# Attention in half query blocks with paired score steps, and another pair of first groups, in a hybrid encoder block

## The diff under test

Attention works on half a query block (256 queries) of one head and two key blocks per step, so each score matmul has 256 columns or fewer. The scores of two steps are one unit on TensorE, into banks 0-1 and 6-7; the accumulator is two banks (2-3); other matmuls have banks 4 and 5, and 6 and 7 while no scores hold them. The two maps are no longer copied out of PSUM: ScalarE scales the second map and VectorE adds the first, both reading the accumulator. There are four buffers of exponentials for three.

The pair of first groups is the first group of each sequence instead of the first two of one. Keys and values of the second sequence's first group go to HBM and come back before that sequence goes on; the halos and states of the convolutions and the scan exist once per sequence. The identity is made by GpSimd and not loaded, and the first tile of x is the first transfer. Priorities come from a new table (`PLAN`), and the scheduler's model holds GpSimd and VectorE apart in operations marked `lk` and has other costs.

```diff
-        groups = [(sq, g) for sq in range(nseq) for g in range(NG)]
+        groups = [(sq, 0) for sq in range(nseq)] + [(sq, g) for sq in range(nseq) for g in range(1, NG)]
+        kblock = lambda gi, i: gi if gi < NP else i
...
+            if e == "pe" and (n.tag == "qk") != rows64:
+                rows64 = not rows64
+                hold += 0.1
...
         def stage_B(gi):
-            for h in range(4):
-                acc = [VT(P_ps, cls="acc") for _ in range(3)]
-                for js in [(j,) for j in range(d + 1)] + [(d + 1, d + 3), (d + 2,)]:
-                    s = VT(P_ps, n=2, cls="qk2" if gi in (0, 1) else "qk")
...
+            steps = [(h, lo, (j, j + 1)) for h in range(4) for lo in (0, 2) for j in range(0, d + lo + 1, 2)]
...
+            def scores(part):
+                plan_ = [(h, lo, VT(P_ps, n=2, cls=cls)) + pieces_of(lo, js) for (h, lo, js), cls in zip(part, ("qk", "qkb"))]
+                def qk(e):
+                    for h, lo, s, pieces, N in plan_:
                         for j, i0, n0, n in pieces:
                             for c in range(2):
                                 last = e.matmul(psum[:, s.s + c, n0:n0 + n],
-                                                rhs=q_()[c * 64:(c + 1) * 64, h, i0 * 128:G], start=True, stop=True)
+                                                rhs=q_()[c * 64:(c + 1) * 64, h, i0 * 128:i0 * 128 + n], start=True, stop=True)
...
+            def half(lo, acc, dt):
+                D_(0.15, lambda e: e.reciprocal(out=smv("rs").rearrange("p (c t) -> p c t", c=2)[:, :, lo:lo + 2],
+                                                in_=psum[:, acc.s:acc.s + 2, 128:259:130]), [acc], [b_rs])
+                D_(0.15, lambda e: e.tensor_scalar(out=rs(1), in0=rs(1), scalar1=smv("neglam"), scalar2=None, op0=ALU.mult),
+                   [b_sm["neglam"]], [b_rs])
...
+                op("act", 2 * act_us(128, ptr=1), scaled, reads=[acc, b_rs], writes=[dt], tag="an")
...
+                D_(2 * dve_us(128, ptr=1), both, [acc, b_rs], [dt])
...
+            for k in range(0, len(steps), 2):
+                for (h, lo, js), (_, _, s, pieces, N) in zip(steps[k:k + 2], scores(steps[k:k + 2])):
+                    if (h, lo) not in accs:
+                        accs[h, lo] = VT(P_ps, n=2, cls="acc")
+                    attend(h, lo, s, pieces, N, accs[h, lo])
...
+        paced(0, *PR["K"][:2], save_v, 1)
...
+                if groups[gi + 1] == (1, 1):
+                    paced(gi - e, FR["B"][0] - 0.1, FR["B"][0] - 0.1, bring_kv, gi + 1)
...
-            if v.cls == "qk":
-                return (0,)
-            if v.cls == "qk2":
-                return (0, 6)
-            if v.cls == "acc":
-                return (2, 3, 4)
+            if v.cls:
+                return {"qk": (0,), "qkb": (6,), "acc": (2,)}[v.cls]
             if attn[1] == 0 and attn[2] == 0:
-                return (5, 6, 7, 4, 3, 2, 1, 0)
-            return (5, 6, 7)
+                return (5, 4, 6, 7, 3, 2, 1, 0)
+            if due < n.pri and p.owner[0] is None:
+                return (4, 5)
+            return (4, 5, 6, 7)
```

More of the change, by code:

```diff
@@ L22 @@
 SUBLN_EPS = 1e-5
+PLAN = {
[10 rows of a table added]
+}
+THIRDS = [(0, {0: 0}, "F", 0), (1, {0: 0}, "F", 1), (0, {1: 8}, "A", 2), (1, {1: 0}, "A", 3), (2, {0: 8, 1: 0}, "F", 4)]
 SEM = 0.10
@@ L104, in __init__, with node @@
         self.grp = 0
-    def node(self, alts, fn, reads=(), writes=(), tab=None, dma=0, pri=None, tag="", after=(), behind=(), visit=None, soft=()):
+    def node(self, alts, fn, reads=(), writes=(), tab=None, dma=0, pri=None, tag="", after=(), behind=(), visit=None, soft=(), lk=False):
         n = Node()
+        n.lk = lk
         n.i = len(self.nodes)
@@ L200, in find_slots @@
             best = None
-            for i in policy["slots"](v, p):
-                if i + v.n <= p.n and all(p.owner[j] is None for j in range(i, i + v.n)):
+            for i in policy["slots"](v, p, n, due):
+                if i + v.n <= p.n and all(p.owner[j] is None and (p, j) not in used for j in range(i, i + v.n)):
                     at = max(p.free_at[j] for j in range(i, i + v.n))
@@ L210, in schedule @@
             best = None
+            due = min((n.pri for n in avail["pe"] if n.tag == "qk"), default=1e9)
             for e in engs:
@@ L241, in schedule @@
                         tt = t + (6.0 if left.get(cur_visit, 0) else 1.4)
+                    if e == "dve" and n.lk:
+                        t = tt = max(t, free["pool"])
+                    elif e == "pool" and t < locked:
+                        t = tt = locked
                     key = (tt, n.pri, n.i)
@@ L269, in schedule @@
                 free[e] = t + hold
+                if e == "dve" and n.lk:
+                    locked = free[e]
                 n.fin = t + hold + TAIL[e]
@@ L617, in build @@
         b_lhalo, b_lcorr, b_ltmp, b_ltok = Buf(), Buf(), Buf(), Buf()
-        b_lhaloc = [Buf() for c in range(4)]
-        b_lstate = [Buf() for c in range(4)]
-        b_fhalo = [Buf() for k in range(24)]
+        b_lhaloc = [[Buf() for c in range(4)] for sq in range(nseq)]
+        b_lstate = [[Buf() for c in range(4)] for sq in range(nseq)]
+        b_fhalo = [[Buf() for k in range(24)] for sq in range(nseq)]
         b_fcorr, b_ftmp = Buf(), Buf()
@@ L653, in load_x @@
             return v
+        SP_ = PLAN["S"]
+        x0 = [[load_x(x_d, 0, t, "XF", pri=-20 if t == 0 else SP_[t - 1]) for t in range(NT)], []]
         node({"sp": 0.1}, lambda e: e.dma_start(out=prm[:, 0:nsmall], in_=par_d[:, 0:nsmall]), writes=[b_prm],
-             dma=nsmall * 512, tag="prm", pri=-9)
-        NP = 2
-        x0 = [[load_x(x_d, 0, t, "XF", pri=-8 if t < 2 else -6.709) for t in range(NT)], []]
+             dma=3 * nsmall * 512, tag="prm", pri=-19)
         stg_v = lambda: slot[:, stg_vt.s:stg_vt.s + 2, :].rearrange("p a b -> p (a b)")
[L661 to L665, removed]
+        node({"sp": 0.1}, lambda e: e.dma_start(out=stg_v()[:, 0:nst], in_=stg_d[:, 0:nst]), writes=[stg_vt, b_stg2],
+             dma=nst * 512, tag="stg", pri=SP_[3], behind=[x0[0][0].ld])
         node({"sp": 0.1}, lambda e: e.dma_start(out=prm[:, nsmall:npar], in_=par_d[:, nsmall:npar]), writes=[b_prmb],
-             dma=(npar - nsmall) * 512, tag="prm", pri=-5.846, behind=[x0[0][1].ld])
+             dma=(npar - nsmall) * 512, tag="prm", pri=SP_[4], behind=[x0[0][0].ld])
         op("pool", 0.6, lambda e: e.memset(smv("mhalf"), -0.5), writes=[b_sm["mhalf"]])
         op("pool", 0.6, lambda e: e.memset(Va[:, 0:8, :, 128:130], 1.0), writes=b_V[0:8])
-        op("dve", 0.2, lambda e: e.tensor_copy(out=ident[:], in_=sv("ident")), reads=[idn, stg_vt], writes=[b_ident])
+        op("pool", 0.2, lambda e: e.memset(ident[:], 1.0), writes=[b_ident], pri=-30)
+        op("pool", 0.5, lambda e: e.affine_select(out=ident[:], in_=ident[:], pattern=[[-1, 128]], compare_op=ALU.is_equal,
+                                                  fill=0.0, base=0, channel_multiplier=1), writes=[b_ident], pri=-29)
         for w, nm in enumerate(("lru_wa", "lru_wx")):
@@ L948, in stage_K @@
                 hT, b_hT = place(gi)[:2]
-                g = groups[gi][1]
+                g = kblock(gi, groups[gi][1])
                 for h in range(4):
@@ L952, in stage_K @@
                     evac(p, KT[:, g, h, :], b_KT[h][g], stg=stg)
+                if 0 < gi < NP:
+                    node({"sp": 0.1}, lambda e, g=g: e.dma_start(out=kv_d[0], in_=KT[:, g, :, :].rearrange("p h q -> p (h q)")),
+                         reads=[b_KT[h][g] for h in range(4)], writes=[b_kvd[0]], dma=524288, tag="kv")
         def stage_V(*gis):
@@ L961, in stage_V, with save_v, bring_kv @@
                 for t in range(NT):
-                    jt = groups[gi][1] * NT + t
+                    jt = kblock(gi, groups[gi][1]) * NT + t
                     p = mm_tm(sl, t, hT, [b_hT[t]], after=[b_V[jt]] + stg)
                     evac(p, Va[:, jt, :, 0:128], b_V[jt], src=lambda p=p: bank(p).rearrange("p (h e) -> p h e", h=4), stg=stg)
+        def save_v(gi):
+            j0 = gi * NT
+            node({"sp": 0.1}, lambda e: e.dma_start(out=kv_d[1].rearrange("p (t h c) -> p t h c", t=NT, h=4), in_=Va[:, j0:j0 + NT, :, 0:128]),
+                 reads=b_V[j0:j0 + NT], writes=[b_kvd[1]], dma=524288, tag="kv")
+        def bring_kv(gi):
+            node({"sp": 0.1}, lambda e: e.dma_start(out=KT[:, 0, :, :].rearrange("p h q -> p (h q)"), in_=kv_d[0]),
+                 reads=[b_kvd[0]], writes=[b_KT[h][0] for h in range(4)], dma=524288, tag="kv")
+            node({"sp": 0.1}, lambda e: e.dma_start(out=Va[:, 0:NT, :, 0:128], in_=kv_d[1].rearrange("p (t h c) -> p t h c", t=NT, h=4)),
+                 reads=[b_kvd[1]], writes=b_V[0:NT], dma=524288, tag="kv")
         def conv_in(p, n, halo, b_halo):
@@ L985, in first @@
                 return e.tensor_scalar(out=o, in0=i, scalar1=w_ap[:, n:n + 1], scalar2=b_ap, op0=ALU.mult, op1=ALU.add)
```

(138 more changed lines are left out.)

168 lines of the change are left out of this document (68 added, 100 removed), and 10 rows, old and new, of the table PLAN.

## The program it belongs to

```python
h = rms_norm(x, norm1_g)
lru_x, lru_gate, q, k, v = split(h @ w_in)          # 5 x 512 columns
out_a = gelu(lru_gate) * rg_lru(causal_dwconv(lru_x))   # a scan along the sequence
# differential attention: 4 heads, two maps of 64 rows each, values of width 128,
# causal in chunks of 64, with a relative bias near the diagonal
p = softmax(q @ k.T * 64**-0.5 + bias)              # (B, H, 2, Q, S)
w = p[:, :, 0] - lam * p[:, :, 1]
out_b = rms_norm(w @ v, subln_g) * (1 - lambda_init)
x = x + concat(out_a, out_b) @ w_out
h = rms_norm(x, norm2_g)
gate, val = split(h @ ffn_w_up)                     # 2 x 3072
x = x + (gelu(causal_dwconv(gate)) * val) @ ffn_w_down
out = rms_norm(x, final_norm_g)
```

## Where the time went without the edit

| | |
|---|---|
| time, median of 3 runs | 1764.8 us (1762.7 to 1765.93) |
| the profiled execution: span of its slowest core (the page gives no time beside it) | 1762.0 us |
| spans of the 8 cores | 1752.4 to 1762.0 us |
| TensorE busy | 1694.3 us (96%) |
| VectorE busy | 1168.4 us (66%) |
| ScalarE busy | 1072.0 us (61%) |
| GpSimd busy | 405.4 us (23%) |
| matmuls on zeros (L720) | 188, 50.0 us busy |
| exponentials of attention (L1119) | 288, mean 1063 ns |
| TensorE's share of the chain that ended last | 83% |

### Profiler output for the unedited kernel

How to read it: one execution, slowest core, us unless ns; L and a number is a source line. 1 busy time by engine, 2 the same in 40 slices (tenths; PEclk the granted TensorE clock), 3 DMA queues, 4 the chain that set the end, 5 groups by cost and what they waited for, 6 DMA issues and landing times.

```text
span 1762.0 us, 31843 instructions; the slowest of 8 cores (1752.4 to 1762.0 us)
## 1 busy us (share of the span) xinstructions
PE 1694.3 (96%) x9445; PEld 803.9 (46%) x9628; DVE 1168.4 (66%) x2035; ACT 1072.0 (61%) x1419; POOL 405.4 (23%) x616
## 2 busy tenths in 40 slices
PE   8978899999999999999999999999999999999998
PEld 4434444444444444444444444444444444444443
DVE  3499857474687675757884597726877268764943
ACT  6778847356786586745854378444884458842721
POOL 2265413020331220113421042201322013210400
PEclk9999999999999999999999999999999999999999
DMA  9945299994447644559569545865458554447641
GB/s 275 293 142 170 69 304 290 290 289 144 147 155 239 191 153 137 190 161 268 187 207 266 149 172 203 230 203 171 147 171 223 189 169 147 161 140 218 223 175 72
DMA packets 165992, 340.53 MB, mean 193 GB/s; under 512 B 73664, under 2 KB 73920, under 8 KB 165696
## 3 DMA queue, kind: packets, MB, share of 16 engines
q1 hardware_dynamic: 165824, 338.49, 61.3%
HBM read 267.14 MB, written 55.57 MB: 183 GB/s over the span
## 4 chain that ended last, share of the span: by engine, by line
PE 83%; issue 5%; DVE 4%; DMA 4%; ACT 3%; POOL 1%; SPq 0%; DVEq 0%; ACTq 0%; POOLq 0%
PE pb L867 45%; PE pb L885 25%; PE pb L1130 6%; PE pb L1097 4%; DMA Va<-w_in 2%; PE pb L1328 1%; ACT PT L1119 1%; PE pb L720 1%; ACT raw L973 0%; DMA Va<-w_up 0%; DMA slot<-wslab 0%; DMA KT<-w_up 0%; DMA mixT<-ob 0%; ACT la L1031 0%; ACT thr L1031 0%
## 5 line engine op out<-in xcount | busy, mean ns | idle before, releaser
L867 PE MATMUL pb<-hT,slot 128*128 128x512 bf16 x3480 | 804.1, 380 | 18.1 <-issue 5.0
L867 PEld LDWEIGHTS pb<-hT,slot 128*128 128x128 bf16 x3584 | 336.0, 98 | 426.1 <-issue 52.3
L1119 ACT ACTIVATE PT<-pb,prm 128x1024 bf16<-128x1024 f32 (+1 forms) x288 | 305.7, 1063 | 153.3 <-PE pb L1097 74.0
L885 PE MATMUL pb<-slot,aT 128*128 128x512 bf16 x1494 | 345.0, 379 | 4.4 <-issue 1.4
L853 POOL TENSOR_TENSOR sm<-sm 128x1 f32<-128x1 f32 (+1 forms) x128 | 97.7, 765 | 633.4 <-DVE sm L850 633.1
L885 PEld LDWEIGHTS pb<-slot,aT 128*128 128x128 bf16 x1536 | 145.1, 98 | 178.7 <-issue 15.0
L1243 DVE TENSOR_TENSOR slot<-pb,slot 128x512 f32<-128x512 f32 x180 | 123.4, 688 | 142.5 <-PE pb L885 141.3
L1233 DVE TENSOR_TENSOR aT<-pb,aT 128x512 bf16<-128x512 f32 x192 | 130.6, 686 | 87.2 <-PE pb L867 82.4
L1130 PEld LDWEIGHTS pb<-Va,PT 128*128 128x128 bf16 x2176 | 142.5, 98 | 69.4 <-issue 20.6
L1130 PE MATMUL pb<-Va,PT 128*128 128x129 bf16 x2176 | 170.5, 221 | 2.0 <-ACT PT L1119 0.9
L990 DVE SCALAR_TENSOR_TENSOR facc<-raw,prm,facc 128x512 f32<-128x512 f32 x192 | 145.4, 761 | 32.1 <-ACT facc L984 22.7
(11 more groups left out here) (138 smaller groups left out, 1662.9 us busy)
## 6 DMA issues: line engine op xcount, KB each, us to landing
slot<-wslab SPq DMA_DIRECT2D x326, 512.0 KB, 4.8
slot<-x SPq DMA_DIRECT2D x80, 512.0 KB, 7.1
wslab<-slot SPq DMA_DIRECT2D x50, 512.0 KB, 8.4
out<-slot SPq DMA_DIRECT2D x28, 512.0 KB, 5.5
x<-slot SPq DMA_DIRECT2D x24, 512.0 KB, 3.7
KT<-w_up SPq DMA_DIRECT2D x20, 512.0 KB, 6.4
Va<-w_up SPq DMA_DIRECT2D x20, 512.0 KB, 6.3
KT<-w_in SPq DMA_DIRECT2D x10, 512.0 KB, 10.6
```

The source lines that it names most:

```text
L867: last = e.matmul(bank(p), lhsT=w[:, kk, cc * 128:(cc + 1) * 128], rhs=src[:, hf * 4 + kk, :], start=(hf == 0 and kk == 0), stop=(hf == 1 ...
L885: last = e.matmul(bank(p), lhsT=src[:, k0 + hf * 4 + kk, t * 128:(t + 1) * 128], rhs=w[:, kk, :], start=(hf == 0 and kk == 0), stop=(hf == ...
L1119: op("act", act_us(2 * N, ptr=1), lambda e, s=s, pt=pt, N=N, h=h: e.activation(out=PT[:, pt.s, :, 0:N], in_=psum[:, s.s:s.s + 2, 0:N], fun ...
```

## Forecast, written ahead of the run

The prediction took TensorE, busy 96% of the span, to bound the kernel. It summed 1764.8 - 18 (scores) - 22 (opening) + 5 (costs) to about 1730 us, range 1702 to 1760, with chances of 0.81 faster and 0.12 slower.

## On the chip

The kernel now needs 1.6% less time.

| | before | after |
|---|---|---|
| time, median of 4 runs | 1763.75 us | 1735.54 us |
| span of the profiled execution | 1762.0 us | 1733.1 us |
| TensorE busy | 1694.3 us (96%) | 1694.0 us (98%) |
| VectorE, ScalarE, GpSimd busy | 1168.4, 1072.0, 405.4 us | 1125.0, 1108.2, 282.9 us |
| matmuls on zeros | 188 | 270 |

The ratio of the times is 0.9838, with a 95% interval of 0.9822 to 0.9853: 29 us faster.

The account below looks back on a forecast made before the run.

Parts of the forecast that it names:

- Score steps: Attention's score matmuls on TensorE: issuing two steps together saves 27 us of entry and exit; about 18 us less net.
- The first number: Entry and exit around score steps: about 0.19 us at each of 288, 55 us in all; 144 entries save 27 us.
- The charge: Score matmuls rising from 640 to 1152, each with its own weight load: 5 to 10 us more for 256-column pieces.
- Opening: Start to 220 us: 20 us less idle and placeholder time, and 2 us from the earlier start.
- The start: Beginning of the kernel: 2 us less from the earlier start.
- The 20 us: TensorE from 100 to 220 us: 20 us less idle and placeholder time, as pairing cuts score steps from 40 to 24.
- Costs: Matmul tiles keeping two PSUM banks while two score steps are open, accumulator drained 64 times instead of 32: 5 us more.
- The strongest way to be slower: Extra weight loads cost the full 0.06 us each (30 us), two-bank evacuation adds 20 us of stalls: about 1775 us.

## Looking back

### Why the time was forecast rightly and its terms were not

The main cause: TensorE bounds the kernel, and the change halves the number of times it goes from 128-row matmuls to the 64-row matmuls of the scores and back. The kernel before has 288 score steps (the score matmuls of one head ahead of one exponential), issued step by step; the changed one issues them in 144 units of two. One round trip costs 0.096 us going in and 0.11 us coming out, so 144 fewer are worth 29 us by the trace, and the kernel became 29 us faster (1763.75 to 1734.6 us). Putting one 128-row matmul back between the two score steps of every unit took 24 us more than putting the same matmul ahead of the unit (1767.3 against 1743.1 us): most of the gain hangs on these changes alone.

Lost time, below, is the span less the real matmuls at their steady pace (1587.2 us in both kernels). It fell from 174.8 to 145.9 us: by 12 us up to 300 us, and after that by 26 us at score steps and 1 us elsewhere, while 10 us more went at matmuls on zeros, which fill holes.

- **Score steps, forecast 27 us less entries and exits, minus 5 to 10 us for weight loads, 18 us net.** The first number was right. The charge was the term that failed: 512 more score matmuls, each with a weight load, cost next to nothing. A step of four matmuls took 0.325 us and one of two 0.322 us. The 0.45 us that I had read for a step of four held a wait of the matmul behind it. After 300 us the loss at score steps fell from 54.8 to 28.8 us, waits included.
- **Opening, forecast 22 us less: 20 us of idle and placeholder time between 100 and 220 us, because the new pair of groups has fewer score steps there, and 2 us from an earlier start.** The start came as forecast (17.6 us lost by 20 us before, 15.4 after). The 20 us did not: between 100 and 220 us, 47.1 us were lost before and 47.2 after. TensorE idled 22 us there before and 12 us after, but 125 matmuls on zeros stand there instead of 56. Forecasting idle time as if it were all to be had was the failed step. Lost time by 300 us still fell by 12 us, from 88.1 to 76.3, ahead of that stretch (5 us by 100 us) and behind it (7 us). The new pair is not needed for that: with the old order of groups and the new attention it was 77.1 us, and the kernel took 1736.2 us against 1734.6; with the new pair alone it was 78.9 us and the kernel 7 us faster than before. Either part takes the opening to about the same level, and the second adds nothing that can be seen. All three kernels had newly fitted priorities, so that these gave it is not excluded.
- **What bounds the opening is in part open.** In a kernel without the matmuls on zeros, weight loads of half the bytes left the loss between 100 and 140 us as it was (30 and 31 us), and TensorE waited for exponentials on ScalarE and for the combination of heads on VectorE; the granted clock was about 0.6 in both. From 60 to 300 us as a whole, half-size loads lost 8 us less.
- **Costs, forecast 5 us, for fewer PSUM banks and more drains of the accumulator.** After 300 us, loss outside score steps and matmuls on zeros was 24.5 us before and 23.5 us after, but some 10 us more were lost at matmuls on zeros. Leaving out those after the first 20 us made nothing faster (1742.0 us; 68.3 us lost after 300 us against 69.5), so they stand for waits, not in the way. Waits outside score steps thus grew by about 9 us; whether banks and drains made them was not tested.
- **The strongest way to be slower** needed 0.06 us per extra weight load and 20 us of stalls. Two extra loads took 3 ns, and of the stalls at most the 9 us above appeared. Its terms add up to 1771 us and not to the 1775 us that were stated.

So the sum of 35 us came near the measured 29 us by errors of opposite sign: scores too small by 8 to 11 us, opening too large by 10, costs too small by about 4. The mechanism of the scores was right; that the whole came so near was luck.

The Trainium skill, "TensorEngine Tiling (Array Packing)", section "Key Properties", says that a change of tiling mode drains TensorE, while tiles of one mode load weights and multiply in parallel. The trace fits both: 0.096 and 0.11 us at the changes, 3 ns for two extra loads. That it is a drain is not shown: the first weight loads of a unit start at 563.47 us together with its matmuls, while in a row of 128-row matmuls the next load starts with the matmul ahead, so a load that cannot be hidden would fit as well.

### What to carry to other kernels

Where TensorE bounds, count its changes between full-row and half-row matmuls, and read their price from the starts of the matmuls around them; in this kernel smaller half-row matmuls in one run were cheaper than large ones one by one. A busy share that includes placeholder matmuls hides what was gained or lost, so count real work at its steady pace. Idle time that falls may have turned into placeholders or waits elsewhere. Two remedies of one stretch may each give the same few microseconds, and both no more, as in the opening here; a chain of waits that names one limit is not yet proof of it.

### What the runs showed of the hardware

- A step of two 64-row matmuls of 512 columns holds TensorE 0.322 us; four with the same columns in all (two of 384, two of 128) 0.325 us; eight of 256, with twice the columns, 0.543 us.
- A single 128-column, 128-row matmul between 64-row ones holds the engine 0.16 us where it takes 0.057 us in a run of its kind. Placed ahead of a unit, 144 of them took about 8 us in all (1743.1 against 1734.6 us).
- Without the matmuls on zeros, with TensorE busy 17 of 40 us, the granted clock between 100 and 140 us was 0.63, a mean between its levels of 1.2 and 2.4 GHz, against 0.96 with them (33 of 40 us busy). The kernel lost 84.5 us by 300 us instead of 76.3.
